# One weight chunk in seven by two transfers, of 119 and of 9 partitions

## The chip, the cores and the metric

The kernel runs on one core of a Trainium2 chip. The metric is the device time of one execution in microseconds (us), as the median of several executions. All data is float32.

## The reference, cut to what matters

The kernel computes one layer of a decoder step for 1024 prompt rows and 8 sample rows (one new token for each of 8 sequences with a cache), all of width 1024. The parts in order:

- z = rmsnorm(x) @ w_in (1024 x 2304), then rotary embedding; two attentions side by side (a window attention with sinks, and a dilated attention with three branches), for the prompt rows against each other and for the sample rows against a cache.
- x = x + norm(heads) @ w_out (1024 x 1024).
- A feed-forward part that looks up experts. Per row and head (8 heads), q = h @ w_q (1024 x 2048) is scored against two sets of 128 sub-keys; the 16 best of the 256 candidate pairs are picked. Each pick names one of 16384 experts. With u and v the two tables of 16384 x 1024:

```
eid  = the 16 picked experts of each row and head          # 128 picks per row
act  = gelu(sum_d h[d] * u[eid, d])
out  = sum over picks of gate * act * v[eid]
```

- y = rmsnorm(x + out), and the new cache buffers, which are for the most part copies of the old ones from memory to memory.

The look-up sets the traffic: 1032 rows x 128 picks x 8 KB (a row of u and the row of v beside it) are 1082 MB. There is no reuse between rows.

## The kernel before, in words

The prompt rows stand in 8 tiles of 128 rows, one row per partition; the sample rows are a ninth tile. The tiles are worked on in 5 groups (`GROUPS`, L37: tile 0; tile 1; tiles 2, 3; tiles 4, 5; tiles 6, 7 and the sample). For each group the stages are: input projection, attention, output projection, and ranking (queries, key scores, top 16). `PHASES` (L226 on) lays the ranking of one group beside the projection and attention of the next. Beside all of this run the picks of the tiles that are already ranked.

**The picks.** A pick is one indirect transfer of GpSimd's queue (L1502, `fetch`): it gathers for the 128 rows of a tile one 8 KB row of `peer_uv` each, 1 MB in all, into one of 11 buffers (7 in `uv_ring`, 4 that are cut from `KV`). There are 1024 picks for the prompt tiles and 8 for the sample. VectorE takes the dot product with h (L2528), ScalarE applies the gelu and builds a diagonal matrix (L2138 to L2145, L1892), and the weighted sum of the v half is done by TensorE (L1820) or by VectorE (L2535). Then the buffer is free, and the pick that comes 11 buffers later may be fetched: `slot_free` waits for just that. A completed transfer raises its semaphore by 16.

**The weights.** They don't fit beside the rest, so each group reads them again, in chunks of 128 partitions x up to 2048 elements (8 KB per partition, 1 MB), through the four buffers of `wbuf`. `W_LOADS` (L63 to L74) lists for each buffer which chunks it takes, in order; a chunk is named ("in", group, part), ("out", group, part) or ("q", group, part), and `W_AT` gives the buffer and the place in its list. SyncE issues the loads in `load_weights` (L1238 to L1258). It first waits until TensorE has used up the buffer's chunk before, then starts one transfer, which raises `wt_in[b]` by 16; for a "q" chunk a second transfer brings the sub-keys. TensorE waits for `wt_in[b]` to reach 16 x (place + 1) before the first product with a chunk (L1552, L1682, L1705, L1717).

**The order of the work.** A planner works out, from a table of stage times, an order for each engine's instructions; SyncE's order follows it (`PLAN_SP`, L883). The orders are fixed when the program is built. SyncE also issues the loads of x, the stores of the results, and the memory-to-memory copies of the cache.

Of the kernel before, what the change touches and what calls it, by code (L numbers as in the profile page):

```python
# [59 lines left out]
EARLY = 1  # L60
HELD = [("kva", 0)] + [x for x in PARTS if x[0] not in ("kva", "kb")]
LAST = len(GROUPS) - 1
W_LOADS = [[("in", 0, ("kva", 1)), ("out", 0, (1, 0))], [("in", 0, ("kb", 0)), ("out", 0, (1, 1))],  # L63
           [("in", 0, ("kb", 1)), ("out", 0, (0, 0))], [("out", 0, (0, 1))]]
for _g in range(len(GROUPS)):
# [7 lines left out]
    for _b in range(2):  # L73
        W_LOADS[_b] += [("q", _g, h) for h in range(_b, HEADS, 2)]  # L74
W_AT = {x: (b, i) for b in range(4) for i, x in enumerate(W_LOADS[b])}


def rows_of(t):
    return NS if t == SAMPLE else P


def width_of(group):
    return sum(rows_of(t) for t in group)
# [359 lines left out]
def weights_of(n):  # L443
# [11 lines left out]
    for chunk in chunks:  # L455
        if chunk in W_AT and W_AT[chunk][1]:
            b, i = W_AT[chunk]
            out.append(AT[user_of(W_LOADS[b][i - 1])])
# [3 lines left out]
def user_of(chunk):  # L462

    kind, g, part = chunk
    if kind == "in":
        return "z", part, GROUPS[max(g, EARLY)][-1]
    if kind == "out":
        return "o", GROUPS[g][-1], part[0]
    return "k", g, 2 * part + 1
# [447 lines left out]
def build(nc, x_all, xT_all, cache_swa, cache_dil, w_in, sinks, w_out, w_q, keys, peer_uv, ident, gain_cols,  # L917
          ffn_gain, final_gain, rope_cs, mask_b, mask_a, mask_sb, mask_sa, rank_codes, eye8, eye_tok, head_mask, h_rows,
          y_p, y_s, swa_p, dil_p, swa_s, dil_s):
    with ExitStack() as ctx:  # L920
        def sb(name, shape, dt=F32):
            return ctx.enter_context(nc.sbuf_tensor(name, shape, dt))
# [4 lines left out]
        def sem(name):  # L927
            return ctx.enter_context(nc.semaphore(name))

        def need(eng, s, n):  # L930

            if n > 0:
                eng.wait_ge(s, n)
# [16 lines left out]
        wbuf = sb("wbuf", [P, 4, 2048])  # L950
# [117 lines left out]
        def held(part):  # L1068

            return uv_ring[:, HELD.index(part), 0:4 * COLS[part[0]][1]]  # L1070

        def columns(t):

            return slice(P * PLACE_IN_GROUP[t], P * PLACE_IN_GROUP[t] + rows_of(t))
# [46 lines left out]
        wt_in = [sem(f"wt_in{b}") for b in range(4)]  # L1121
# [105 lines left out]
        def _(sp):  # L1227
            def chunk_of(part):

                c, half = part  # L1230
                w = COLS[c][1]
                c0 = KD * sum(COLS[x][1] for x in CHUNKS[:CHUNKS.index(c)]) + 4 * w * half
                return w_in[:, c0:c0 + 4 * w]
# [4 lines left out]
            def load_weights(b, i):  # L1238
                kind, g, part = W_LOADS[b][i]
                if i:  # L1240
                    was, wg, wpart = W_LOADS[b][i - 1]
                    if was == "in":
                        sp.wait_ge(z_mm, Z_PARTS[wpart, GROUPS[max(wg, EARLY)][-1]])
                    elif was == "out":
                        sp.wait_ge(o_mm, 2 * OI[GROUPS[wg][-1]] + wpart[0] + 1)
                    else:
                        sp.wait_ge(k_mm, 16 * wg + 2 * (wpart + 1))
                    if kind == "out" and g == LAST and part[0] == 0:
                        sp.wait_ge(s_fold, 1)
                if kind == "in":  # L1250
                    src = chunk_of(part)
                    sp.dma_start(wbuf[:, b, 0:src.shape[1]], src).then_inc(wt_in[b], 16)
                elif kind == "out":
                    c0 = 4096 * part[0] + 2048 * part[1]
                    sp.dma_start(wbuf[:, b, :], w_out[:, c0:c0 + 2048]).then_inc(wt_in[b], 16)
                else:
                    sp.dma_start(wbuf[:, b, :], w_q[:, 2048 * part:2048 * (part + 1)]).then_inc(wt_in[b], 16)
                    sp.dma_start(keysT[:, b, :, :], keys[:, 2 * part:2 * part + 2, :]).then_inc(keys_in[b], 16)  # L1258


# [1 line left out]
            for b in range(4):  # L1262
                for i in range(len(W_LOADS[b]) - 1):
                    at = user_of(W_LOADS[b][i])
                    kind, g, part = W_LOADS[b][i + 1]
# [135 lines left out]
            load_xT(0)  # L1401
            load_held(("kva", 0))
            load_weights(0, 0)
            for dst, src in ((idn[:, :], ident), (gcol[:, :, :], gain_cols)):
                sp.dma_start(dst, src).then_inc(c_in, 16)
            load_weights(1, 0)
            load_weights(2, 0)
            sp.dma_start(rcs[:, :, :], rope_cs).then_inc(c_in, 16)
            for part in HELD[1:3]:
# [15 lines left out]
            for what, s in PLAN_SP:  # L1425
                if what == "stage":
# [34 lines left out]
                    if s[0] == "o" and s[2] == 1 and s[1] == GROUPS[GROUP_OF[s[1]]][0] and 0 < GROUP_OF[s[1]] < LAST:  # L1461
                        g = GROUP_OF[s[1]]
# [72 lines left out]
        def _(pe):  # L1535
            seen = {"ze": 0, "zv": 0, "ox": 0, "hv": 0, "ng": 0, "ke": 0, "sm": 0, "pe": 0, "vo": 0}

            def z(part, t):
                (c, half), g = part, GROUP_OF[t]
                i = ZI[c, t]  # L1540
                w, R = COLS[c][1], rows_of(t)
                if g <= EARLY and part in HELD:
                    weights = held(part)
                else:
                    b, j = W_AT["in", 0 if g <= EARLY else g, part]
                    weights = wbuf[:, b, 0:4 * w]
                if t == GROUPS[g][0] and g != EARLY:

                    if g < EARLY and part in HELD:
                        pe.wait_ge(held_in[HELD.index(part)], 16)  # L1550
                    else:
                        pe.wait_ge(wt_in[b], 16 * (j + 1))  # L1552
                    if part == PARTS[0]:
                        need(pe, o_x2, seen["ox"])
                        need(pe, a_max, seen["sm"])
                if half == 0:
                    if c == CHUNKS[0]:
                        pe.wait_ge(x_g, ORDER.index(t) + 1)
                    need(pe, z_ev, i - 1)
                for k in range(4):  # L1560
                    m = pe.matmul((acc if g == EARLY else pS)[0:R, 512 * (i % 2):512 * (i % 2) + w],  # L1561
                                  xT[t][:, 4 * half + k, :], weights[:, k * w:(k + 1) * w], start=(half == 0 and k == 0),
                                  stop=(half == 1 and k == 3), skip_group_check=True)
                m.then_inc(z_mm, 1)
# [113 lines left out]
            def out_projection(t, half):  # L1678
                g, R = GROUP_OF[t], rows_of(t)
                at = [W_AT["out", g, (half, part)] for part in range(2)]  # L1680
                for b, j in at:
                    pe.wait_ge(wt_in[b], 16 * (j + 1))  # L1682
                pe.wait_ge(n_T, OI[t] + 1)
                need(pe, o_x2, OI[t])
                need(pe, a_max, seen["sm"])
                for k in range(KD):
                    b = at[k // 4][0]
                    m = pe.matmul(pS[0:R, half * 512:(half + 1) * 512], hT[g][:, k, columns(t)],  # L1688
                                  wbuf[:, b, k % 4 * 512:(k % 4 + 1) * 512], start=(k == 0), stop=(k == KD - 1))
                m.then_inc(o_mm, 1)  # L1690
# [10 lines left out]
            def queries(g, i):  # L1701
                n = 16 * g + i
                b, j = W_AT["q", g, i // 2]
                if i % 2 == 0:
                    pe.wait_ge(wt_in[b], 16 * (j + 1))  # L1705
                if i == 0:
                    pe.wait_ge(h_T, sum(len(x) for x in GROUPS[:g + 1]))
                    pe.wait_ge(a_o, HEADS)
                need(pe, k_ev, n)
                for k in range(KD):  # L1710
                    m = pe.matmul(pA[:, 0:width_of(GROUPS[g])], wbuf[:, b, k * 256 + i % 2 * P:k * 256 + (i % 2 + 1) * P],  # L1711
                                  hT[g][:, k, :], start=(k == 0), stop=(k == KD - 1))
                m.then_inc(q_mm, 1)

            def first_queries(h):
                b, j = W_AT["q", 0, h]
                pe.wait_ge(wt_in[b], 16 * (j + 1))  # L1717
                if h == 0:
                    pe.wait_ge(h_T, len(GROUPS[0]))
                    pe.wait_ge(a_o, HEADS)  # L1720
                need(pe, k_ev, 2 * h)
                for k in range(KD):
                    m = pe.matmul(pA[:, 0:256], hT[0][:, k, :], wbuf[:, b, k * 256:(k + 1) * 256],
                                  start=(k == 0), stop=(k == KD - 1))
                m.then_inc(q_mm, 2)
# [110 lines left out]
            for what, s in PLAN_OF["PE"]:  # L1836
# [6 lines left out]
                kind = s[0]  # L1843
                if kind == "xm":
                    square_sums(s[1])
                elif kind == "z":
                    z(s[1], s[2])
                elif kind == "zt":
                    z_transposes(s[1], s[2])
# [860 lines left out]
```

## Time and profile before

| | |
|---|---|
| median of 3 executions | 3150.6 us (3148.54 to 3152.16) |
| the profiled execution, its own time | 3151.49 us |
| its span, first to last instruction | 3149.9 us |
| mean granted TensorE clock | 0.956 of full speed |
| busy, share of the span | TensorE 83%, VectorE 77%, ScalarE 59%, GpSimd 44% |
| transfers | 1258.27 MB, mean 399 GB/s |
| time of their packets, share of 16 DMA engines | 84.4% (GpSimd's queue q0), 14.2% (SyncE's queue q1) |

The two lines on transfers are to be read together: a core has 16 DMA engines, which all queues share. The share says how much of their time the packets took, the GB/s what was moved in it. A share of 1.00 or a little over (packets can overlap by some nanoseconds) means that all sixteen were at work throughout.

### The profile page before, as it was taken

How to read it: one execution, taken by the hardware profiler on the slowest of the kernel's cores; microseconds unless marked ns; L12 is line 12 of the kernel's file. 1: busy time of each engine (PE TensorE's matmuls, PEld its weight loads, DVE VectorE, ACT ScalarE, POOL GpSimd, SP SyncE). 2: the span in 40 equal slices, each digit the busy share in tenths (PEclk: the TensorE clock that was granted, in tenths of full speed). 3: DMA queues.
4: the chain of work that ended last, by engine and by line, in shares of the span. 5: the costliest groups of instructions: out<-in, count | busy, mean ns of one | idle time of the engine just before them, and what ended most of it. 6: DMA issues, size and time to landing. Idle time of an engine off the chain costs nothing.

```text
span 3149.9 us, 36727 instructions
## 1 busy us (share of the span) xinstructions
PE 2628.7 (83%) x8686; PEld 1417.5 (45%) x8686; DVE 2434.5 (77%) x5531; ACT 1846.2 (59%) x5949; POOL 1372.0 (44%) x1044
## 2 busy tenths in 40 slices
PE   7777789889999889888899788888888877767776
PEld 4444455454655445454445444433354433434332
DVE  1288687887788988778888877777889997777775
ACT  1246555687555578655456677735555665555554
POOL 0034333344342445434334445424444456656663
PEclk9889899999999999989998999979999999999999
DMA  9999999999999999999999999999999999999996
GB/s 347 356 404 420 387 401 420 420 417 415 384 406 415 384 421 413 419 374 408 398 363 373 411 377 416 408 349 402 421 420 420 408 407 413 421 421 421 421 422 277
DMA packets 189056, 1258.27 MB, mean 399 GB/s; under 512 B 24592, under 2 KB 32616, under 8 KB 44432
## 3 DMA queue, kind: packets, MB, share of 16 engines
q0 software_dynamic: 149760, 1086.39, 84.4%
q1 hardware_dynamic: 39080, 169.54, 14.2%
q8 instruction: 69, 1.13, 0.1%
q14 instruction: 147, 1.20, 0.1%
HBM read 1247.08 MB, written 43.37 MB: 410 GB/s over the span
## 4 chain that ended last, share of the span: by engine, by line
DMA 36%; DVE 23%; PE 19%; ACT 7%; issue 6%; DVEq 5%; POOL 2%; ACTq 1%; SPq 1%; POOLq 0%
DMA uv_ring<-in_peer_uv,idx 23%; PE acc L1820 8%; DMA KV<-in_peer_uv,idx 7%; DVE uv_ring L2528 7%; DVE accs L2535 4%; PE pS L1561 3%; PE pS L1688 2%; PE pA L1711 2%; POOL uv_ring L1502 2%; DVE KV L2528 2%; ACT bent L2142 2%; ACT wv L2145 1%; DMA hb<-h_scr,hrow 1%; PE acc L1561 1%; DMA o_all<-in_cache_swa 1%
## 5 line engine op out<-in xcount | busy, mean ns | idle before, releaser
L1502 POOL DMA_INDIRECT uv_ring<-in_peer_uv,idx x817 | 1066.5, 1305 | 1441.4 <-PE acc L1820 1073.7
L1820 PE MATMUL acc<-uv_ring,diag 128*128 128x512 f32 x1960 | 993.1, 639 | 286.6 <-ACT diag L1892 284.3
L2528 DVE SCALAR_TENSOR_TENSOR uv_ring<-uv_ring,hb 128x1024 f32<-128x1024 f32 x822 | 992.0, 1221 | 254.8 <-DMA uv_ring<-in_peer_uv,idx 236.6
L1820 PEld LDWEIGHTS acc<-uv_ring,diag 128*128 128x128 f32 x1960 | 364.1, 199 | 735.5 <-ACT diag L1892 390.7
L2138 ACT ACTIVATE cube<-dots 128x1 f32<-128x1 f32 x1032 | 205.5, 199 | 752.0 <-DVE uv_ring L2528 599.2
L2535 DVE SCALAR_TENSOR_TENSOR accs<-uv_ring,wv,accs 128x1024 f32<-128x1024 f32 x327 | 418.6, 1280 | 35.3 <-ACT wv L2145 34.2
L2142 ACT ACTIVATE bent<-dots,cube 128x1 f32<-128x1 f32 x1032 | 399.2, 387 | 73.5 <-issue 2.1
L1502 POOL DMA_INDIRECT KV<-in_peer_uv,idx x207 | 288.6, 1394 | 284.7 <-PE acc L1820 227.4
L1834 PE MATMUL acc<-maskB,zeros 128*96 128x256 f32 x1668 | 410.7, 386 | 0.0
L1834 PEld LDWEIGHTS acc<-maskB,zeros 128*96 128x96 f32 x1668 | 274.6, 167 | 179.5 <-issue 114.5
L1820 PE MATMUL acc<-KV,diag 128*128 128x512 f32 x496 | 249.2, 630 | 81.8 <-ACT diag L1892 81.3
L2528 DVE SCALAR_TENSOR_TENSOR KV<-KV,hb 128x1024 f32<-128x1024 f32 x210 | 255.1, 1221 | 72.0 <-DMA KV<-in_peer_uv,idx 64.6
L1892 ACT ACTIVATE diag<-diag,wv 128x128 f32<-128x128 f32 x614 | 246.7, 402 | 51.1 <-issue 1.8
L2145 ACT ACTIVATE wv<-bent,dots 128x1 f32<-128x1 f32 x614 | 237.3, 386 | 43.1 <-issue 0.3
L1892 ACT ACTIVATE diag<-idn,gates 128x128 f32<-128x128 f32 x614 | 228.3, 387 | 0.0
L1711 PE MATMUL pA<-T,wbuf 128*128 128x256 f32 (+2 forms) x1024 | 214.1, 364 | 14.4 <-ACT sc L1892 8.1
L1561 PE MATMUL pS<-wbuf,T 128*128 128x512 f32 (+1 forms) x504 | 208.1, 558 | 6.7 <-DMA wbuf<-in_w_in 6.7
L1711 PEld LDWEIGHTS pA<-T,wbuf 128*128 128x128 f32 x1024 | 179.9, 196 | 61.5 <-issue 31.6
L2145 ACT ACTIVATE wv<-bent,half 128x1 f32<-128x1 f32 x418 | 161.6, 387 | 30.0 <-issue 1.0
L1820 PEld LDWEIGHTS acc<-KV,diag 128*128 128x128 f32 x496 | 90.4, 196 | 192.6 <-ACT diag L1892 109.6
L1561 PEld LDWEIGHTS pS<-wbuf,T 128*128 128x128 f32 x504 | 96.1, 194 | 98.7 <-issue 88.1
L1688 PE MATMUL pS<-wbuf,T 128*128 128x512 f32 (+1 forms) x288 | 127.2, 595 | 5.3 <-issue 2.9
(285 smaller groups left out, 2566.8 us busy)
## 6 DMA issues: line engine op xcount, KB each, us to landing
wbuf<-in_w_q SPq DMA_DIRECT2D x40, 1024.0 KB, 10.1
out_dil_s<-in_cache_dil SPq DMA_DIRECT2D x8, 4092.0 KB
wbuf<-in_w_in SPq DMA_DIRECT2D x26, 1024.0 KB, 9.7
wbuf<-in_w_out SPq DMA_DIRECT2D x20, 1024.0 KB, 9.8
uv_ring<-in_peer_uv,idx POOLq DMA_INDIRECT x817, 14.9
uv_ring<-in_w_in SPq DMA_DIRECT2D x6, 1024.0 KB, 16.0
keysT<-in_keys SPq DMA_DIRECT2D x40, 128.0 KB, 12.8
T<-in_xT_all SPq DMA_DIRECT2D x8, 512.0 KB, 15.8
```

Source lines behind the costliest of these rows:

```text
L1502: pool.indirect_dma_start(row_of(p), None, peer_uv, bass.IndirectOffsetOnAxis(rows, 0))\
L1561: m = pe.matmul((acc if g == EARLY else pS)[0:R, 512 * (i % 2):512 * (i % 2) + w], xT[t][:, 4 * half + k, :], weights[:, k * w:(k + 1) * w ...
L1688: m = pe.matmul(pS[0:R, half * 512:(half + 1) * 512], hT[g][:, k, columns(t)], wbuf[:, b, k % 4 * 512:(k % 4 + 1) * 512], start=(k == 0), ...
L1711: m = pe.matmul(pA[:, 0:width_of(GROUPS[g])], wbuf[:, b, k * 256 + i % 2 * P:k * 256 + (i % 2 + 1) * P], hT[g][:, k, :], start=(k == 0), s ...
L1820: m = pe.matmul(acc[0:R, side * 512:(side + 1) * 512], w, row[:, D + side * 512:D + (side + 1) * 512], start=first, stop=last, skip_group_ ...
L1834: pe.matmul(acc[0:96, 0:256], zeros[:, :], maskB[:, 0:256], start=False, stop=False, skip_group_check=True)
L1892: return act.activation(out, in_, ACT.Copy, scale=scale)
L2138: act.activation(cube[:, c], x, ACT.Square, scale=CUBE)
L2142: act.activation(bent[:, c], x, ACT.Tanh, scale=cube[:, c], bias=x)
L2145: act.activation(wv[:, c], bent[:, c], ACT.Identity, scale=by, bias=by).then_inc(g_w, 1)
L2528: dve.scalar_tensor_tensor(row, row, GELU_C, h, ALU.mult, ALU.mult, accum_out=dots[:, slot:slot + 1]).then_inc(u_dot, 1)
L2535: dve.scalar_tensor_tensor(accs[:, t % ROWS, :], row_of(p)[:, D:2 * D], wv[:, slot:slot + 1], accs[:, t % ROWS, :], ALU.mult, ALU.add).the ...
```

## The change

A chunk in seven of those that groups 1 to 4 read (the "q" chunks 3 and 7 of each of the four groups, and the "in" chunk ("qb", 1) of groups 2, 3 and 4, which makes 11 of 78) is loaded by two transfers one behind the other, partitions 0 to 118 and partitions 119 to 127. Both raise the same semaphore by 16. The counts that TensorE waits for are worked out anew in `W_LANDED`, so that it waits for both parts. The data, the buffers, the order of the loads and all other transfers stay.

```
+def parts_of_load(chunk):
+
+    kind, g, part = chunk
+    if kind == "q" and g and part % 4 == 3 or kind == "in" and g > EARLY and part == ("qb", 1):
+        return (0, 119), (119, 128)
+    return ((0, 128),)
+
+
+W_LANDED = [[16 * sum(len(parts_of_load(x)) for x in W_LOADS[b][:i + 1]) for i in range(len(W_LOADS[b]))] for b in range(4)]
...
                 if kind == "in":
                     src = chunk_of(part)
-                    sp.dma_start(wbuf[:, b, 0:src.shape[1]], src).then_inc(wt_in[b], 16)
                 elif kind == "out":
                     c0 = 4096 * part[0] + 2048 * part[1]
-                    sp.dma_start(wbuf[:, b, :], w_out[:, c0:c0 + 2048]).then_inc(wt_in[b], 16)
+                    src = w_out[:, c0:c0 + 2048]
                 else:
-                    sp.dma_start(wbuf[:, b, :], w_q[:, 2048 * part:2048 * (part + 1)]).then_inc(wt_in[b], 16)
+                    src = w_q[:, 2048 * part:2048 * (part + 1)]
+                for p0, p1 in parts_of_load(W_LOADS[b][i]):
+                    sp.dma_start(wbuf[p0:p1, b, 0:src.shape[1]], src[p0:p1, :]).then_inc(wt_in[b], 16)
+                if kind == "q":
                     sp.dma_start(keysT[:, b, :, :], keys[:, 2 * part:2 * part + 2, :]).then_inc(keys_in[b], 16)
...
-                        pe.wait_ge(wt_in[b], 16 * (j + 1))
+                        pe.wait_ge(wt_in[b], W_LANDED[b][j])
```

The last replacement stands at all four waits of TensorE for `wt_in`.

## Rows read from the trace of the kernel before

**Rows 1.** The page: chain that ended last, share of the span by engine and line.
```profile
DMA 36%; DVE 23%; PE 19%; ACT 7%; issue 6%; DVEq 5%; POOL 2%; ACTq 1%; SPq 1%; POOLq 0%
DMA uv_ring<-in_peer_uv,idx 23%; PE acc L1820 8%; DMA KV<-in_peer_uv,idx 7%; DVE uv_ring L2528 7%; DVE accs L2535 4%; PE pS L1561 3%; PE pS L1688 2%; PE pA L1711 2%; POOL uv_ring L1502 2%; DVE KV L2528 2%; ACT bent L2142 2%; ACT wv L2145 1%; DMA hb<-h_scr,hrow 1%; PE acc L1561 1%; DMA o_all<-in_cache_swa 1%
```

**Rows 2.** The page: mean DMA share in tenths and GB/s, in 40 slices.
```profile
DMA  9999999999999999999999999999999999999996
GB/s 347 356 404 420 387 401 420 420 417 415 384 406 415 384 421 413 419 374 408 398 363 373 411 377 416 408 349 402 421 420 420 408 407 413 421 421 421 421 422 277
```

**Rows 3.** Busy time in stretches, with granted clock, DMA share and GB/s.
```profile
500.00:700.00 200.00, 172.32 (x621) 93.61 (x620) 159.62 (x409) 137.75 (x458) 76.83 (x65) 0.97 1.01 420
1100.00:1300.00 200.00, 179.19 (x717) 101.90 (x716) 165.54 (x341) 164.29 (x532) 102.08 (x79) 1.00 1.01 417
1500.00:1700.00 200.00, 180.93 (x515) 90.20 (x516) 166.79 (x450) 102.52 (x330) 71.67 (x59) 0.93 0.94 372
2250.00:2450.00 200.00, 171.07 (x570) 95.46 (x568) 174.90 (x460) 117.37 (x386) 91.90 (x72) 0.98 1.01 420
2650.00:3080.00 430.00, 317.44 (x995) 167.53 (x993) 315.51 (x439) 243.67 (x772) 285.65 (x172) 0.98 1.01 421
```

**Rows 4.** The chain in order of time, 2700 to 3105 us: start, duration, what.
```profile
2909.96 22.14 DMA uv_ring<-in_peer_uv,idx
2934.83 22.11 DMA uv_ring<-in_peer_uv,idx
2959.67 23.09 DMA KV<-in_peer_uv,idx
```

**Rows 5.** VectorE's waits from 2650 to 3080 us: total, times, longest.
```profile
DVE uv_ring L2528 <- DMA uv_ring<-in_peer_uv,idx: 71.1, 54, 2.2
DVE KV L2528 <- DMA KV<-in_peer_uv,idx: 37.6, 30, 2.2
```

**Rows 6.** GpSimd's longest wait from 1500 to 1700 us.
```profile
POOL uv_ring L1502 <- PE acc L1820: 122.2, 32, 11.9
```

**Rows 7.** SyncE in order of time: six of the 11 loads in question.
```profile
418.54 0.33 SPq L1257 DMA_DIRECT2D wbuf<-in_w_q  x1
1010.51 0.33 SPq L1257 DMA_DIRECT2D wbuf<-in_w_q  x1
1446.33 0.34 SPq L1257 DMA_DIRECT2D wbuf<-in_w_q  x1
1630.67 0.33 SPq L1257 DMA_DIRECT2D wbuf<-in_w_q  x1
2310.35 0.33 SPq L1257 DMA_DIRECT2D wbuf<-in_w_q  x1
2435.80 0.33 SPq L1257 DMA_DIRECT2D wbuf<-in_w_q  x1
```

**Rows 8.** The page: DMA issues, KB each, median us to landing.
```profile
wbuf<-in_w_q SPq DMA_DIRECT2D x40, 1024.0 KB, 10.1
wbuf<-in_w_in SPq DMA_DIRECT2D x26, 1024.0 KB, 9.7
```

**Rows 9.** TensorE in order of time: query products after the load at 2435.80.
```profile
2454.30 3.80 PE L1711 MATMUL pA<-T,wbuf 128*128 128x264 f32 x16
```

**Rows 10.** TensorE's waits for weights, 300 to 2500 us, and SyncE's longest.
```profile
PE pS L1561 <- DMA wbuf<-in_w_in: 6.7, 1, 6.7
...
SPq L1341 <- DVE accs L2555: 550.1, 8, 320.6
```

**Rows 11.** The page: DMA queues; packets, MB, time as a share of 16 engines' span.
```profile
q0 software_dynamic: 149760, 1086.39, 84.4%
q1 hardware_dynamic: 39080, 169.54, 14.2%
q8 instruction: 69, 1.13, 0.1%
q14 instruction: 147, 1.20, 0.1%
```

More of the change, by code:

```diff
@@ L1681, in out_projection @@
                 for b, j in at:
-                    pe.wait_ge(wt_in[b], 16 * (j + 1))
+                    pe.wait_ge(wt_in[b], W_LANDED[b][j])
                 pe.wait_ge(n_T, OI[t] + 1)
@@ L1704, in queries @@
                 if i % 2 == 0:
-                    pe.wait_ge(wt_in[b], 16 * (j + 1))
+                    pe.wait_ge(wt_in[b], W_LANDED[b][j])
                 if i == 0:
@@ L1716, in first_queries @@
                 b, j = W_AT["q", 0, h]
-                pe.wait_ge(wt_in[b], 16 * (j + 1))
+                pe.wait_ge(wt_in[b], W_LANDED[b][j])
                 if h == 0:
```

## The prediction

> **What bounds the kernel now.** I read the chain of waits first. Its largest part is transfers, 36%, and nearly all of that is the gathers of `peer_uv` [rows 1]. The slices of the page then show that the DMA engines are busy at 9 tenths or more in all slices but the last, and that the rate stands at 420 to 422 GB/s again and again but never over that [rows 2]. The table by stretches says the same more sharply: from 500 to 700, 1100 to 1300, 2250 to 2450 and 2650 to 3080 us the mean share of the sixteen DMA engines is 1.01, at 417 to 421 GB/s [rows 3]. A mean of 1.01 leaves no engine with room. So in these stretches the bound is not "the DMA" as a pool of bytes, but each of sixteen engines at its own limit.
>
> The limit of one engine follows. A gather is 128 rows of 8 KB, 1.049 MB; at 421 GB/s that is 2.49 us, and 430 us hold 172 gathers, 2.50 us each [rows 3]. Spread evenly, an engine carries 8 rows in 2.49 us, 0.311 us a row. From 2650 to 3080 us a gather lands 22.1 to 23.1 us after its issue [rows 4], the length of nine gathers; with 11 buffers the queue is as full as it can be, and VectorE waits 108.7 us for landings in that stretch [rows 5].
>
> Not every stretch is like this. From 1500 to 1700 us (a projection with TensorE busy for 181 of 200 us) the share is 0.94 at 372 GB/s [rows 3], and GpSimd waits 122 us for TensorE to free a buffer [rows 6]. There the DMA engines stand idle at times, and some more work for them costs nothing.
>
> **What the change does to a load.** No byte is added or removed. What changes is which engine carries which row. 128 rows over sixteen engines are 8 rows each. Nothing in the rows shows how a transfer of 119 partitions is spread. From below: as evenly as can be, 8 rows for the fullest engine, and the 9 rows add one, so 1 row more than before on some engines, 0.31 us a load, 3.4 us over 11 loads. From above: all 119 rows on one engine, 119 x 0.311 = 37 us instead of 2.5, and 34.5 us x 11 = 380 us in all. Between them I take equal shares: all the loads that the trace shows land as even shares would (10.1 and 9.7 us for 128 partitions beside gathers that take turns with them [rows 8], far from 37 us), and 119 has, up to 16, only the divisor 7 above 1. That gives 7 engines with 17 rows each. The 9 rows go one each to 9 engines, of which I take seven to be the same. Seven engines then carry 18 rows and not 8: 10 rows more, 10 x 0.311 = 3.1 us more per load. The other nine carry 0 or 1 row, up to 2.5 us less.
>
> [...]
>
> **Why the relief of nine engines is worth nothing.** Every gather needs all sixteen engines, and its semaphore is complete with the slowest. An engine that has less to do runs ahead only until the 11 buffers are all asked for; then it idles until the slowest engines let a buffer go. So in a bound stretch the time moves by the 3.1 us of the seven, and what the nine save is idle time. Small fetches of instructions make some engines fuller than others already (216 packets, 2.3 MB [rows 11], each on one engine); wherever these fall, an engine among the seven has no spare time, as the share of 1.01 says.
>
> **The sum.** 11 loads x 3.1 us = 34.2 us of work more on the fullest engines. How much of it ends up in the time depends on whether such an engine idles later.
> - The two loads at 2310 and 2436 us [rows 7]: the share is 1.01 from there to 3080 us [rows 3]. All passes on: 6.2 us.
> - The six loads from 418 to 1011 us (the first and the last of them [rows 7]): each is followed, before the long idle stretch at 1500 us, by one at 1.01, 500 to 700 or 1100 to 1300 us, where the whole program moves by what the fullest engine is late. All passes on: 18.7 us.
> - The three loads from 1446 to 1631 us [rows 7]: they lie in or ahead of the stretch at 0.94, where the sixteen engines idle for (1.01 - 0.94) x 200 = 14 us on the mean, the fullest ones less. I take 7 of their 9.3 us as hidden (bounds 0 and 9.3): 2.3 us.
>
> Together 27 us. The profiled execution took 3151.49 us, 1.6 over its span and 0.9 over the median, so nothing is to be corrected: 3150.6 + 27 = 3178 us.
>
> **What else the edit touches.** Eleven more issues on SyncE's queue, 0.33 us each [rows 7]: 3.6 us on an engine that waits hundreds [rows 10]. The chunk itself lands later. On a full engine its rows take turns with those of the gathers, so 10 rows more are up to 20 row times, 6.2 us; 9.7 becomes up to 16 us [rows 8]. The load at 2435.80 is issued at the earliest 18.5 us before the next query products [rows 9], which are still those of the chunk before, so its own use is later still. TensorE waits once, 6.7 us, for a weight chunk from 300 to 2500 us [rows 10]. I put this at 0; if the cover is gone at some of the loads, 1 to 5 us each. The sub-keys behind a "q" chunk wait with it on the seven engines, with the same cover.
>
> **Rivals.**
> - *The seven engines have room* (it goes faster). If the engines that hold the gathers back are among the nine that are relieved, each load takes up to 8 rows, 2.5 us, off them: 11 x 2.5 = 27 us less, 3123 us. It decides once the seven have over 3.1 + 2.5 = 5.6 us of spare time per load, 62 us in all, before they become the slowest. Against it: a share of 1.01 in the stretches [rows 3], and 98.8% over the whole span [rows 11], which leaves 38 us of idle time for the mean engine, its start and end included. Half relief, 3137 us, is as far as I can see it go. 5%.
>  [...] The views don't part the engines, so no row shows which are late.
> - *The transfer is spread evenly after all*, or the buffers hide the unevenness: 0 to 3.4 us, 3151 to 3154 us. For it: only 11 MB of 1258 are moved in the new way. Against it: in a full stretch nothing is left to hide behind. 9%.
> - *Much of it is absorbed*: the loads before 1446 us are carried as a longer queue, and not as a shift, into the slices with a low rate, the 11th, 14th, 18th and 21st, at 384, 384, 374 and 363 GB/s [rows 2]; then the two late loads and a third of the rest pass on, 7 to 18 us, 3158 to 3169 us. 11%.
> - *Weights come late*, and TensorE, in order, holds up all behind it, over the 27 us: 3185 us and more. 4%.
>
> **The numbers.** The forecast as reckoned, 20 to 34 us, 3170 to 3185 us, has 71%. Faster by over 0.2% (6.3 us, about what a measurement of this kernel can tell from no change) is 5%, within it 9%, slower 86%. The range that leaves out some 2 in 10 goes from 3160, which takes in most of the absorbed case, to 3188, which takes in the full 34.2 us and one late chunk.
>
> **What would show it.** The rate over the span falls from 399 to about 396 GB/s at the same bytes, and the sum of the queues' shares falls below 98.8%, since nine engines wait. From 2650 us on all is as before, 421 GB/s and 22 us from issue to landing, only some 25 us later; the last query load is issued near 2460 us and not 2436. In the 20 to 30 us after a split load the rate dips below 420 GB/s. The median landing of the 11 split loads is 14 to 16 us. I am wrong if the stretch around 2300 to 2450 us keeps 420 GB/s and its start has not moved; and wrong about the spreading if a part of 119 partitions lands as fast as a chunk of 128 did.

## The result, and the profile after

| | median, us | lowest to highest | runs |
|---|---|---|---|
| before | 3151.18 | 3148.54 to 3152.16 | 4 |
| after | 3264.11 | 3260.28 to 3269.22 | 4 |

The ratio is 1.0355, 95% interval [1.034, 1.037]: 113 us slower, or 10.3 us for each of the 11 split loads. The forecast was slower too, but 27 us, 2.5 us a load, and the range ended at 3188. The direction holds; the size is four times what was forecast.

The profiled execution of after took 3269.22 us (span 3267.4). Its page, in the order slices, transfers, queues, the chain of waits:

```profile
DMA  8999999999999999999999999999999999999996
GB/s 328 366 405 419 379 367 370 359 412 410 374 386 369 328 409 416 418 366 366 394 337 332 385 383 393 420 345 399 419 382 403 372 407 412 421 421 421 422 419 271
DMA packets 189058, 1258.28 MB, mean 385 GB/s; under 512 B 24593, under 2 KB 32617, under 8 KB 44433
q0 software_dynamic: 149760, 1086.39, 83.5%
q1 hardware_dynamic: 39080, 169.54, 14.4%
DMA 41%; PE 22%; DVE 17%; ACT 7%; issue 6%; DVEq 3%; POOL 2%; ACTq 1%; SPq 1%; POOLq 0%
```

The engines are still busy at 9 tenths or more [rows 2]. The bytes are the same (before: 1258 MB at 399 GB/s), and the shares of the two large queues nearly so, 83.5 + 14.4 against 84.4 + 14.2 [rows 11]. But the span is 117 us longer. Nearly equal shares of a longer span mean that the packets themselves took longer: 97.9% of 3267.4 us is 3199 us for the mean engine, 98.6% of 3149.9 us was 3106. So 93 of the 117 us are longer packets and only some 24 us idle time. Had only the fullest engines got more rows, the busy time would have stayed at 3106 us and all of the rise would be idle time. The chain has 41% of transfers instead of 36% [rows 1].

Next, who waits for it: VectorE's waits for gathers over the whole span, of before and then of after (total, times, longest).

```profile
DVE uv_ring L2528 <- DMA uv_ring<-in_peer_uv,idx: 236.6, 198, 3.0
DVE KV L2528 <- DMA KV<-in_peer_uv,idx: 64.6, 50, 3.4
```

```profile
DVE uv_ring L2541 <- DMA uv_ring<-in_peer_uv,idx: 338.6, 228, 8.5
DVE KV L2541 <- DMA KV<-in_peer_uv,idx: 73.5, 55, 7.4
```

These grow by 111 us, nearly the whole difference, and the longest goes from 3.0 to 8.5 us: the loss comes in lumps. Where they lie is seen at the last two split loads. SyncE, in order of time:

```profile
2406.44 0.66 SPq L1269 DMA_DIRECT2D wbuf<-in_w_q  x2
```

```profile
2541.35 0.66 SPq L1269 DMA_DIRECT2D wbuf<-in_w_q  x2
```

Stretches of after around them, and the tail (start and end, length, then busy time of PE, PEld, DVE, ACT, POOL; granted clock, DMA share, GB/s):

```profile
2395.00:2405.00 10.00, 9.38 (x39) 6.57 (x38) 9.40 (x26) 4.55 (x16) 2.63 (x2) 1.00 1.02 417
2411.00:2427.00 16.00, 10.60 (x31) 5.70 (x29) 7.73 (x21) 6.39 (x24) 5.51 (x5) 0.89 1.02 254
2430.00:2440.00 10.00, 6.72 (x24) 4.54 (x25) 8.84 (x28) 4.61 (x15) 1.11 (x2) 1.00 1.01 421
2546.00:2562.00 16.00, 9.64 (x29) 4.52 (x27) 8.25 (x26) 5.69 (x17) 5.66 (x6) 0.97 1.02 250
2765.00:3195.00 430.00, 316.37 (x991) 167.68 (x990) 313.74 (x435) 241.69 (x767) 279.49 (x170) 0.98 1.01 420
```

Read the last two columns together. Before and after the split load: share 1.02 and 1.01, 417 and 421 GB/s. During it: share still 1.02, but 254 GB/s. All engines are busy and move 60% of the bytes. 16 us at 254 and not 420 GB/s lose 16 x (1 - 254/420) = 6.3 us in this window alone. A load of 128 partitions in the kernel before, at the place of the first of these two loads, shows no such dip:

```profile
2314.00:2319.50 5.50, 4.49 (x12) 1.71 (x10) 3.44 (x11) 3.26 (x11) 2.90 (x2) 1.00 1.01 419
```

The queue lines of the same window say whose rows are slow (packets, MB, share of 16 engines): after, 2411 to 2427 us, GpSimd's queue and SyncE's; then GpSimd's of before, from 2411 to 2427 us too.

```profile
q0 software_dynamic: 424, 3.07, 77.9%
q1 hardware_dynamic: 201, 0.99, 24.1%
```

```profile
q0 software_dynamic: 907, 6.59, 99.0%
```

3.07 MB are 375 rows of 8 KB, and 0.779 of 16 engines x 16 us for them is 0.53 us a row; before it is 0.315 us. So the rows of the gathers, whose own shape has not changed, take 1.7 times as long. The chain of after, in order of time (start, duration, what), has a gather of 36.4 us beside the first of these loads and one of 33.6 us beside the second; its others from 2200 to 2700 us take 14 to 25 us, and those of before in this region 18 to 26.5:

```profile
2361.74 19.80 DMA uv_ring<-in_peer_uv,idx
...
2393.96 36.38 DMA KV<-in_peer_uv,idx
...
2535.50 33.55 DMA uv_ring<-in_peer_uv,idx
```

### The profile page after: what moved, and what is told of

It is laid out like the page before. It is cut to its first block, busy times and chain, and to the rows that moved or that the text cites. A ratio compares the mean times of both kernels' runs of the same rounds, so it can differ in the third digit from the quotient of the medians.

```text
span 3267.4 us, 36738 instructions
## 1 busy us (share of the span) xinstructions
PE 2662.7 (81%) x8686; PEld 1436.0 (44%) x8686; DVE 2437.7 (75%) x5531; ACT 1846.8 (57%) x5949; POOL 1362.8 (42%) x1044
## 3 DMA queue, kind: packets, MB, share of 16 engines
q0 software_dynamic: 149760, 1086.39, 83.5%
q1 hardware_dynamic: 39080, 169.54, 14.4%
## 4 chain that ended last, share of the span: by engine, by line
DMA 41%; PE 22%; DVE 17%; ACT 7%; issue 6%; DVEq 3%; POOL 2%; ACTq 1%; SPq 1%; POOLq 0%
DMA uv_ring<-in_peer_uv,idx 29%; PE acc L1833 9%; DMA KV<-in_peer_uv,idx 7%; DVE uv_ring L2541 5%; PE pS L1574 3%; DVE accs L2548 3%; PE pS L1701 3%; PE pA L1724 2%; POOL uv_ring L1515 2%; ACT bent L2155 2%; DVE KV L2541 2%; ACT wv L2158 1%; DMA hb<-h_scr,hrow 1%; ACT diag L1905 1%; PE acc L1574 1%
## 5 line engine op out<-in xcount | busy, mean ns | idle before, releaser
L1833 PE MATMUL acc<-uv_ring,diag 128*128 128x512 f32 x1960 | 1019.6, 653 | 358.2 <-ACT diag L1905 355.7
L1833 PEld LDWEIGHTS acc<-uv_ring,diag 128*128 128x128 f32 x1960 | 372.0, 204 | 819.0 <-ACT diag L1905 471.9
## 6 DMA issues: line engine op xcount, KB each, us to landing
keysT<-in_keys SPq DMA_DIRECT2D x40, 128.0 KB, 18.8
```

The source lines that it names most:

```text
L1833: m = pe.matmul(acc[0:R, side * 512:(side + 1) * 512], w, row[:, D + side * 512:D + (side + 1) * 512], start=first, stop=last, skip_group_ ...
```

## The experiments

Two theories stood after this. **A**, the prediction's own: only the rows of the fullest engine count, 10 more a load. **B**: beside that, a load that writes the buffer in another cut than the whole 128 can make packets slower, its own and those of the gathers beside it. My reason for B was that engines then hinder each other where they write. That is a guess: no view shows which engine writes where, and what I expected by B in experiments 1, 7, 8 and 10 to 12 is an estimate that rests on it. A rival **C** came later: each transfer has a fixed price on a full queue. Unless said otherwise an experiment changes all 11 loads, in `parts_of_load`; ratios are to before on the same chip.

**1. Even shares: 112 + 16.** Sixteen engines with 7 + 1 rows, as many as in a whole load (how many engines a transfer takes is shown in experiment 6).

```
-        return (0, 119), (119, 128)
+        return (0, 112), (112, 128)
```

> The same 11 chunks are split at partition 112: transfers of 112 and of 16 partitions. Both counts divide by 16, so all sixteen engines take 7 rows and then 1, 8 in all, as in the undivided load: no engine carries more than before. Theory A, my prediction's (what costs is that seven engines carry 10 rows more): the kernel before within 0.3%, 3151 us, at most 3 us for the second transfers. [...]

3185.3 us (3171.2 to 3187.53) against 3152.42; 1.0089 [1.006, 1.0117], 28 us by the ratio. A gives 0 here; B had 30 to 110 us, and this lies at the lower edge. So 85 of the 113 us go with the uneven shares, and about 2.5 us a load (1.7 to 3.4 by the interval) remain without any, at full share and 285 GB/s, where a whole load in the same kernel keeps 419 (one window behind each):

```profile
2328.00:2333.00 5.00, 4.38 (x19) 2.77 (x18) 4.76 (x14) 1.59 (x6) 1.50 (x1) 1.00 1.01 419
2343.00:2349.00 6.00, 4.09 (x11) 1.52 (x9) 2.61 (x6) 2.61 (x10) 3.52 (x3) 1.00 1.02 285
```

**2. The imbalance alone.** The loads stay whole; two copies from memory to memory, of 49 and 21 rows, put 10 rows on each of seven engines and nothing on the others. The page has 24746 packets under 512 B against 24592 before, 14 for each of the 11 places, so seven for each copy (experiment 6); that both take the same seven is not shown.

```
+                if extra:
...
+                    for rows in (49, 21):
...
+                        sp.dma_start(spare[at:at + rows, :], w_q[r0:r0 + rows, 0:2048]).then_inc(spare_out, 16)
```

> The 11 loads are whole again; behind each, SyncE issues two copies from memory to a scratch area in memory that nobody reads, of 49 and of 21 rows of 8 KB. Both counts divide by 7 and by no greater number up to 16, so seven engines should carry 10 rows more per load, 3.1 us, as the prediction reckoned for the change, but nothing more is written into SBUF. Theory A as the prediction had it: 27 us slower, 3170 to 3185 us, and that can't explain 113 us. If seven engines' extra rows alone cost 10 us a load (A in a stronger form): 3240 to 3270 us. Theory B: the imbalance alone costs its own 3.1 us a load or less, 15 to 35 us in all; the rest of the 113 us is not there.

3180.69 us (3175.74 to 3182.24) against 3152.42; 1.0084 [1.0065, 1.0103]: +28 us (20 to 32 by the interval) where the sum of the prediction has 27. 10 rows on seven engines cost what it said they cost. But experiments 1 and 2, each with one half of the change, add up to 56 and not 113 us: together the two do more than each by itself. The table behind the experiments shows how. Here the window behind the copies is at full rate:

```profile
2337.50:2349.00 11.50, 9.06 (x29) 4.81 (x28) 8.38 (x21) 7.01 (x25) 6.15 (x5) 1.00 1.02 422
```

**3. and 4. The late loads and the early loads alone.** Conditions that split only the two at 2310 and 2436 us, and only the first six [rows 7].

```
-    if kind == "q" and g and part % 4 == 3 or kind == "in" and g > EARLY and part == ("qb", 1):
+    if kind == "q" and g == LAST and part % 4 == 3:
```

> Only the last two of the 11 chunks (query chunks 3 and 7 of group 4, at about 2310 and 2436 us) are split at 119, the other nine are whole. The prediction had these two pass on fully, at 3.1 us each: 6 us, 3157 us. By what the change cost, 113 us over 11 loads, 10.3 us each: 21 us, 3172 us, with the 2411 to 2427 us pattern of the changed kernel twice. Under 10 us would say that the early loads cost far more than the late ones.

3174.72 us (3168.88 to 3178.68) against 3152.42; 1.0065 [1.0043, 1.0087]: 22 us (median), 11 for each.

```
+    if kind == "q" and g in (1, 2) and part % 4 == 3 or kind == "in" and g in (2, 3) and part == ("qb", 1):
```

> Only the first six of the 11 chunks (from 418 to 1011 us in the kernel before) are split at 119. The prediction had them pass on fully; at 10.2 us each that is 61 us, 3213 us, and with the 22 us of the last two there are 30 us left for the three between, 10 us each, so that nothing of them would be absorbed. If the early ones are partly absorbed (ratio to the last two under 0.8): under 3205 us. If they cost more than the late ones: over 3222 us.

3215.5 us (3214.39 to 3216.41) against 3152.75; 1.0198 [1.0181, 1.0215]: 63 us, 10.5 for each. The three in the middle are left with 113 - 22 - 63 = 28 us, some 9 each, if the parts add up; with the three intervals it is 28 give or take 10, 6 to 13 each. Early and late loads have nearly the same price.

**5. Each shape by itself.** The 11 loads are whole. At the end of the kernel, with nothing beside it: loads of n partitions, three of each, each issued when the one before has landed; then two copies of 119 rows to memory. One execution.

```
+            for n in (128, 119, 112, 120, 96, 64, 32, 9):
+                for _ in range(3):
+                    sp.dma_start(wbuf[0:n, 0, :], w_q[0:n, 0:2048]).then_inc(alone_in, 16)
...
```

> All loads are whole as before; after all else is done SyncE loads one chunk again and again into the same buffer, waiting for each, with 128, 119, 112, 120, 96, 64, 32 and 9 partitions of 8 KB, three times each, and then copies 119 rows twice from memory to memory; so no gather runs beside them. Engine time of a row 0.311 us: 128 rows on sixteen engines 2.5 us, 119 on seven 17 x 0.311 = 5.3 us, 112 on sixteen 2.2 us, 120 on fifteen 2.5 us, each with a fixed part F of some 2 us. Theory A: exactly these. [...] If 119 takes far over 5.3 us + F even alone (15 us), neither the gathers nor the imbalance are needed, and the shape by itself is slow; if it takes 37 us it runs on one engine.

SyncE, in order of time; a load's length is the distance to the next issue. Three loads of 128 partitions, two of 119, two of 120:

```profile
3153.17 0.36 SPq L1500 DMA_DIRECT2D wbuf<-in_w_q  x1
3158.20 0.36 SPq L1500 DMA_DIRECT2D wbuf<-in_w_q  x1
3163.20 0.33 SPq L1500 DMA_DIRECT2D wbuf<-in_w_q  x1
...
3167.98 0.29 SPq L1500 DMA_DIRECT2D wbuf<-in_w_q  x1
3176.57 0.29 SPq L1500 DMA_DIRECT2D wbuf<-in_w_q  x1
...
3217.39 0.33 SPq L1500 DMA_DIRECT2D wbuf<-in_w_q  x1
3223.97 0.33 SPq L1500 DMA_DIRECT2D wbuf<-in_w_q  x1
```

128: 5.03, 5.00 and 4.78 us; 119: 8.59 (and 9.27, 8.85); 120: 6.58. The others: 112, 5.15 to 5.60; 96, 5.14 to 5.34; 64, 4.86 to 4.91; 32, 3.03 to 3.20; 9, 2.44 to 2.55. 119 partitions alone take 4.0 us more than 128 (8.90 against 4.94 in the mean). Seventeen rows against eight at 0.311 us would be 2.8, and a copy of the same 119 rows to memory takes 8.19. So alone a load of 119 is only somewhat dearer than A has it; the large price appears beside gathers. And 64 partitions take as long as 128, twice the bytes.

**6. The same with memory as the target.** Copies of n rows from memory to memory, two of each, then loads of 127 and of 16 partitions. One execution.

```
+            for i, n in enumerate((128, 120, 112, 119, 70, 127)):
+                for r in range(2):
+                    at = 128 * (2 * i + r)
+                    sp.dma_start(spare[at:at + n, :], w_q[0:n, 0:2048]).then_inc(alone_in, 16)
...
```

> All loads whole; after all else is done, one at a time and each waited for: copies from memory to memory of 128, 120, 112, 119, 70 and 127 rows of 8 KB, twice each, then loads into SBUF of 127 and of 16 partitions, twice each. [...] With a row at 0.311 us and a fixed part F (about 2 us): equal shares over the greatest divisor up to 16 give 128 and 120 rows 8 per engine 2.5 us, 112 7 rows 2.2, 119 on seven 5.3, 70 on fourteen 1.6, 127 on one 39.5 us, each plus F. Shares as even as can be would give 2.5 us + F for 119 and for 127 alike. The load of 127 partitions into SBUF on one engine meets no other and takes 39.5 us + F too.

The second copy of 119 rows and the first of 70, then the two of 127, and then two loads of 127 partitions:

```profile
3192.05 0.73 SPq L1501 DMA_DIRECT2D spare<-in_w_q  x1
3200.33 0.79 SPq L1501 DMA_DIRECT2D spare<-in_w_q  x1
...
3209.33 0.62 SPq L1501 DMA_DIRECT2D spare<-in_w_q  x1
3251.20 0.57 SPq L1501 DMA_DIRECT2D spare<-in_w_q  x1
3292.67 0.27 SPq L1506 DMA_DIRECT2D wbuf<-in_w_q  x1
3333.55 0.24 SPq L1506 DMA_DIRECT2D wbuf<-in_w_q  x1
3374.72 0.32 SPq L1506 DMA_DIRECT2D wbuf<-in_w_q  x1
```

119 rows: 8.28 us; 127 rows: 41.87 and 41.47 us, and as a load 40.88 and 41.17. The rest: 128, 5.17 to 5.36; 120, 5.44 to 5.67; 112, 4.84 to 4.91; 70, 4.4 to 4.6. From 70 to 119 rows are 7 more on each of seven engines, from 119 to 127 rows 110 more on one engine: (41.5 - 8.3) / 110 = 0.302 us a row. The packets agree: beside one of 8 KB for each row a transfer has some under 512 B, 16 with 128, 112 or 16 rows, 15 with 120, 14 with 70, 7 with 119 (the second copy: 126 packets) and 1 with 127 (128 packets). With the times this reads as one for each engine at work: 127 rows on one engine, 119 on seven. So for these counts the spreading that the prediction took (equal shares on a number of engines that divides the rows) is borne out.

The queue lines of four windows of 6 us, with one transfer in each, tell how long a row takes: loads of 128, of 64 and of 120 partitions (experiment 5, from 3152.9, 3246 and 3211.2 us on), and the copy of 120 rows to memory (experiment 6, from 3163.2 us on).

```profile
q1 hardware_dynamic: 144, 1.05, 48.9%
q1 hardware_dynamic: 80, 0.52, 37.3%
q1 hardware_dynamic: 135, 0.98, 71.3%
q1 hardware_dynamic: 135, 0.98, 49.4%
```

The share of 16 engines x 6 us, by the rows: 0.37 us for 128 partitions, but 0.56 for 64 and 0.57 for 120, where the same 120 rows to memory take 0.40. The packets beyond the rows are 16, 16, 15 and 15. So a load can slow its own rows with no gather beside it, also with equal shares on fifteen engines, and it isn't the reading: the source is the same as the copy's.

**7. 120 + 8.** Fifteen engines with 8 rows, the fullest has 9. The page counts 77 packets under 512 B more than before, 11 x (15 + 8 - 16).

```
+        return (0, 120), (120, 128)
```

> [...] Theory A alone (only the fullest engine's extra rows cost): 1 row x 0.311 us x 11 = 3.4 us, 3156 us. [...]

3200.34 us (3198.49 to 3203.21) against 3155.45; 1.0142 [1.0125, 1.0159]: +45 us, 4.1 a load, above the 3185 to 3195 us that I expected by B from the prices of the change and of experiment 1. A has 3, and experiments 5 and 6 tell why it is more: 120 partitions into SBUF have slow rows even alone. The window behind one: full share, 246 GB/s.

```profile
2351.00:2359.00 8.00, 3.99 (x12) 1.65 (x11) 3.60 (x12) 3.53 (x11) 4.21 (x3) 0.97 1.04 246
```

**8. Eight transfers of 16 partitions.** Perfectly balanced, one row for each engine in each: 1233 packets under 512 B more than before, where 16 for each transfer and not for each load are 11 x 7 x 16 = 1232.

```
+        return tuple((16 * i, 16 * i + 16) for i in range(8))
```

> The 11 chunks are loaded by eight transfers of 16 partitions each, one row per engine and transfer, 8 rows in all: no engine has more than before, and no engine more than its share at any time. [...] Theory A: within 0.3% of before, 3152 us. [...] If the extra transfers themselves were the cost (8 and not 2), it would be 7 times what one further transfer costs, and the split at 112 would then have cost about a seventh of this run.

3232.56 us (3228.66 to 3232.96) against 3155.45; 1.0238 [1.0221, 1.0255]: +77 us, 7.0 a load, without any imbalance at all. By B I had 30 to 85 us.

```profile
2378.00:2390.00 12.00, 9.10 (x25) 4.15 (x24) 7.45 (x21) 5.61 (x21) 4.99 (x5) 1.00 1.03 229
```

**9. The 119 rows to memory.** Whole loads, and beside each a copy of 119 rows from memory to memory: the same 17 rows on each of seven engines (77 packets under 512 B more than before, 7 for each copy), on top, but not into SBUF.

```
+                    for rows in (119,):
```

> Loads whole; behind each of the 11 one copy of 119 rows of 8 KB from memory to a scratch area in memory: 17 rows on each of seven engines, the same transfer as the change's first, but with no SBUF partition written. Theory B: rows keep 0.31 to 0.32 us, so 17 x 0.311 = 5.3 us a load, 58 us in all, less some 8 that idle stretches take in: 3195 to 3212 us, and no stretch in which the share is 1.0 and the rate near 250 GB/s. If the slowness came with the shape of the transfer (seven engines, 17 rows in a row each, one source row behind another in memory) and not with SBUF: over 3260 us.

3202.6 us (3193.63 to 3206.07) against 3155.45; 1.014 [1.0117, 1.0163]: +47 us, 4.3 for each copy. 17 rows more at 0.311 would be 5.3. So seven *more* rows than the change adds cost 66 us *less*, when they don't go into SBUF. They are read from memory as the load's rows are, so the reading isn't what slows. The rate holds:

```profile
2355.00:2370.00 15.00, 12.09 (x41) 6.58 (x39) 9.71 (x24) 7.54 (x27) 6.94 (x6) 1.00 1.01 423
```

**10. Halves: 64 + 64.**

```
+        return (0, 64), (64, 128)
```

> [...] Theory A: within 0.3% of before. [...]

3193.76 us (3191.81 to 3202.03) against 3152.75; 1.0128 [1.0111, 1.0145]: +41 us, 3.7 a load, above the 20 to 35 us that I expected by B. The window is the last but one below.

**11. and 12. The same cuts, other partitions.** Until here B and C (a fixed price for each transfer) were not apart: every cut had more transfers. These two keep number and size of the transfers of 10 and of 8, and change only which partitions go together (and with them which rows of the source). The cut shown is that of 11; 12 has `tuple((i, 128, 8) for i in range(8))`, 8 apart.

```
-        return (0, 119), (119, 128)
+        return tuple((i, 128, 2) for i in range(2))
...
+                    sp.dma_start(wbuf[p0:p1:step, b, 0:src.shape[1]], src[p0:p1:step, :])
```

> Each of the 11 chunks comes in two transfers of 64 partitions, but of the even and of the odd ones, not of the lower and the upper half. Both have the same numbers as the halves, which cost +41 us (3.7 us a load): two transfers of 64 rows, sixteen engines, 4 rows for each. [...] Rival C (two transfers, half the rows for each, cost by their number and size): as the halves, +35 to +45 us, 3188 to 3198 us. Theory A (only the rows of the fullest engine count): 0.

> Each of the 11 chunks comes in eight transfers of 16 partitions, 8 apart (0, 8, ..., 120; then 1, 9, ..., 121; and so on). The eight transfers of 16 partitions side by side cost +77 us, 7.0 us a load. [...] Theory B: 0 to 12 us (eight issues are some 3 us of the queue's order), 3151 to 3165 us. Rival C (cost by number of transfers): about +77 us again, 3220 to 3235 us. Theory A: 0.

| 11 loads as | us (lowest to highest) | before | ratio |
|---|---|---|---|
| lower, upper 64 | 3193.76 (3191.81 to 3202.03) | 3152.75 | 1.0128 [1.0111, 1.0145] |
| even, odd 64 | 3151.88 (3146.47 to 3155.78) | 3152.12 | 0.9996 [0.9987, 1.0005] |
| 8 x 16 side by side | 3232.56 (3228.66 to 3232.96) | 3155.45 | 1.0238 [1.0221, 1.0255] |
| 8 x 16, 8 apart | 3194.58 (3188.2 to 3196.74) | 3152.12 | 1.0135 [1.0119, 1.015] |

The even-and-odd cut costs nothing (by B I had 0 to 8 us), where halves of the same number and size cost 41 us. That settles it against C for two transfers: it is not that there are two, but which partitions each has. One window behind a split load of each, halves first:

```profile
2356.00:2363.00 7.00, 6.46 (x18) 2.89 (x17) 6.47 (x23) 4.23 (x15) 3.04 (x3) 1.00 1.03 295
```

```profile
2311.00:2318.00 7.00, 6.16 (x16) 2.47 (x14) 5.15 (x16) 3.61 (x12) 2.90 (x2) 1.00 1.01 419
```

Full share at 295 GB/s against full share at 419. The eighth apart went against my expectation of 0 to 12 us: it saves 35 of 77 us and keeps 42 (275 to 302 GB/s in windows of 8 to 12 us behind one load). That expectation, like the 0 to 8 us for even and odd, rested on my assumption of which engine writes which partitions, which no view shows; by it this cut should have been as good as free. Measured are 0 us for the whole load and for even and odd, +41 for halves, +42 for the eighth apart and +77 for eight side by side, and with two blocks of unequal size 28 (112 + 16), 45 (120 + 8) and 113 (119 + 9). That what sets the price is *which partitions* each transfer has is shown by the two pairs; why it does is not.

**How long, and how slow.** The packet records of the traces give a size for each cut. Behind each of the 11 loads there is one stretch, 7 us or longer, in which the gathers' rows take over 0.4 us in the mean of each microsecond (but for single gaps) and not 0.315. The table has, as means over the 11, its length and a row's time in it, and what this alone should cost: length x (1 - 0.315 / row), an estimate. The ends of a stretch are found to 1 us only.

| 11 loads as | stretch, us | a gather's row, us | estimate, us a load | measured, us a load |
|---|---|---|---|---|
| 112 + 16 | 8.1 | 0.53 | 3.3 | 2.5 to 3.0 |
| halves | 9.7 | 0.56 | 4.2 | 3.7 |
| 120 + 8 | 10.2 | 0.57 | 4.6 | 4.1 |
| 8 x 16, 8 apart | 11.2 | 0.50 | 4.1 | 3.8 |
| 8 x 16 side by side | 14.6 | 0.66 | 7.6 | 7.0 |
| 119 + 9 | 18.8 | 0.53 | 7.6, and 3.1 for 10 rows | 10.3 |

Even and odd, like the kernel before, have no such stretch. Two things follow. Longer rows account for the whole price of every even cut, so little is left for C, a price for each transfer, in the eight-fold cuts too. And 119 + 9 slows a row no more than 112 + 16, but for 2.3 times as long: a load with 17 rows on seven engines needs 17 x 2 turns if each takes turns with a gather's row, 34 x 0.53 = 18 us, an estimate, beside 18.8 in the table. That is how the two halves of the change do more together than apart. All 11 stretches of the change last 18 to 21 us, the three in the middle too.

## Why the prediction was wrong, step by step

- **The bound** held. The engines' own limit, not bytes or buffers, sets the time: experiment 2 adds 10 rows to seven engines and pays for them one to one (28 us, where the prediction's sum has 27).
- **The spreading** held: 119 rows on seven engines, 17 each (experiments 5 and 6: 7 packets under 512 B, 8.28 us for the copy). That each of these seven also gets one of the 9 rows is taken, not shown.
- **The step that failed is the price of a split load**: "7 engines then carry 18 rows and not 8: 10 rows more, 10 x 0.311 = 3.1 us". The number of rows is right as far as it is shown, and by experiment 2 so is their price when they don't go into SBUF. What failed is the tacit second half, that a row costs 0.311 us however the others are placed. I had bounded the spreading from both sides, but not the duration of a row: its rows all came from loads and gathers of 128 partitions, and nothing in the profile of before shows another shape going into SBUF. A split load cost 10.3 us: some 3 of imbalance and 7 of slower packets, 0.53 and not 0.315 us for a gather's row, for 18 to 21 us. The share of 1.01 was read as sixteen engines each at a limit of its own; a share tells that they are busy, not that a row takes its shortest time.
- **The absorption of the three middle loads**, 7 of 9.3 us, is neither borne out nor excluded. They cost 28 of 113 us, give or take 10, where three at 10.4 would be 31. So most of their price passed on, but whether 0 or 7 us of it was hidden is within the noise.
- **"Weights late"** held at 0. TensorE's waits for weights between 300 and 2650 us are one, 6.2 us, as before [rows 10].
- **The rivals.** That the relieved nine held the gathers back is excluded by 28 us more in experiment 2, and by 10.3 us a load. Even spreading fails on 127 rows in 41 us. No rival had slower packets; the case "over 27 us" was there with 4%, for another reason.
- **What was to show it.** Announced: 396 GB/s; found 385. Announced: the last query load near 2460; found 2541. The dips came, but far deeper than idle engines make them: the share stayed at 1.02, which alone told the mechanism apart. The tail is as before (420 GB/s in the window above; landings 22 us: 22.78 at 3071.94 in the chain). The sum of all shares fell to 98.1%, as forecast, and misled: it hides 93 us of longer packets. The direction held partly by the forecast's own mechanism, for some 28 of the 113 us by experiment 2. The median landing of the split loads, announced as 14 to 16 us, is in no view. But the sub-keys behind the eight split "q" chunks landed 24.8 to 28.4 us after their issue, where those behind the same chunks took 11.5 to 15.2 us before; so the chunks ahead of them very likely were late by more than announced.

What stays open: why just these cuts have slow rows. For 120 partitions it is shown that they do, alone (0.57 us a row against 0.40 as a copy to memory) and beside gathers. But which engine writes which partition, for 128 and for other counts, and in which order, is in no view, so that engines hinder each other where they write stays a guess.

## What to carry to other kernels

Beside gathers that keep all sixteen engines busy, leave a load of 128 partitions whole. If it must be cut, the one cut that was free here is even and odd; two blocks (112 + 16, 64 + 64, 120 + 8) cost 2.5 to 4.1 us a load, eight transfers 3.8 or 7.0, and a count that divides by few engines costs its rows on top and keeps the slow stretch open longer (119 + 9: 10.3 us a load, 18 to 21 us). And when a price per row comes from rows of one shape only, give the duration a bound from both sides, as well as the number.

## What the runs showed of the hardware that I had not expected

- Busy DMA engines at a share of 1.01 to 1.04 can move 229 to 302 GB/s as well as 420. The share of busy time doesn't tell; share and rate together do.
- The slow shape slows the other queue too: a gather whose own shape had not changed has rows of 0.53 us and not 0.315.
- 64 partitions alone take 4.9 us, as 128 do (4.8 to 5.0), with rows of 0.56 and not 0.37 us; 32 take 3.1.
- 127 partitions take 41 us, eight times as long as 128.

None of the twelve kernels beats the one before; the even-and-odd cut equals it.
